# A list scheduler's duration table and waiting terms set anew, in a hybrid attention and convolution layer on eight cores

**Profile.** How to read it: one execution, slowest core, us unless ns; L and a number is a source line. 1 busy time by engine, 2 the same in 40 slices (tenths; PEclk the granted TensorE clock), 3 DMA queues, 4 the chain that set the end, 5 groups by cost and what they waited for, 6 DMA issues and landing times.

```text
span 999.6 us, 20521 instructions; the slowest of 8 cores (992.8 to 999.6 us)
## 1 busy us (share of the span) xinstructions
PE 870.9 (87%) x5228; PEld 468.8 (47%) x5228; DVE 765.2 (77%) x986; ACT 729.1 (73%) x1380; POOL 242.3 (24%) x283
## 2 busy tenths in 40 slices
PE   1788978989868888799888999988999999999977
PEld 1345635544456555555444644543444444444423
DVE  1957776566685799868989788888999687877876
ACT  3474674857647788788989799888898686886846
POOL 3000000000065684624544350440403002000200
PEclk9889998999987999899999899999999999999989
DMA  9972002007063422420222000001900013042302
GB/s 208 191 160 64 1 21 66 1 1 112 17 107 64 86 44 43 75 54 2 43 86 42 3 2 2 1 2 22 172 10 1 1 54 127 22 158 85 96 1 84
DMA packets 16525, 58.26 MB, mean 58 GB/s; under 512 B 2464, under 2 KB 2592, under 8 KB 13472
## 3 DMA queue, kind: packets, MB, share of 16 engines
q0 software_dynamic: 5328, 29.13, 17.0%
q1 hardware_dynamic: 11088, 27.83, 8.3%
HBM read 77.70 MB, written 8.39 MB: 86 GB/s over the span
## 4 chain that ended last, share of the span: by engine, by line
PE 56%; DVE 19%; issue 10%; ACT 9%; POOL 3%; DMA 1%; SPq 1%; DVEq 1%; ACTq 0%; POOLq 0%
DVE racc L1314 11%; PE bk L857 7%; PE bk L1004 7%; PE bk L1006 7%; PE bk L1017 6%; PE bk L868 6%; PE bk L1046 5%; PE bk L1073 4%; PE bk L962 4%; PE bk L963 3%; POOL pt L1617 2%; ACT pt L1260 2%; DVE xh L1317 2%; PE bk L1084 1%; PE bk L894 1%
## 5 line engine op out<-in xcount | busy, mean ns | idle before, releaser
L1260 ACT ACTIVATE pt<-bk,rstdk 128x512 bf16<-128x512 f32 (+3 forms) x640 | 366.1, 624 | 59.3 <-PE bk L1006 28.2
L1314 DVE TENSOR_TENSOR racc<-racc,pt 128x1024 f32<-128x1024 f32 (+3 forms) x304 | 344.5, 1133 | 54.6 <-POOL pt L1617 21.4
L1004 PE MATMUL bk<-QpT,KcT 128*128 128x512 bf16 (+3 forms) x640 | 222.1, 351 | 16.0 <-ACT pt L1260 11.6
L1006 PE MATMUL bk<-QrT,KrT 128*128 128x512 bf16 (+3 forms) x640 | 221.9, 351 | 0.0
L1617 POOL TENSOR_TENSOR pt<-pt,maskb 128x256 bf16<-128x256 bf16 x128 | 135.7, 1074 | 269.8 <-ACT pt L1260 269.3
L1017 PE MATMUL bk<-pt,Vp 128*128 128x512 bf16 (+3 forms) x640 | 187.9, 349 | 7.8 <-POOL pt L1617 7.2
L1004 PEld LDWEIGHTS bk<-QpT,KcT 128*128 128x128 bf16 x640 | 62.7, 98 | 96.8 <-issue 53.8
L1017 PEld LDWEIGHTS bk<-pt,Vp 128*128 128x128 bf16 x640 | 61.7, 98 | 72.7 <-issue 15.8
L962 PE MATMUL bk<-w_kv,xk 128*128 128x192 bf16 x512 | 87.5, 266 | 2.7 <-ACT cst L1211 1.8
L963 PE MATMUL bk<-xk 128*128 128x128 bf16 x512 | 85.9, 235 | 0.0
L1006 PEld LDWEIGHTS bk<-QrT,KrT 128*128 128x128 bf16 x640 | 62.9, 98 | 45.0 <-issue 1.4
(11 more groups left out here) (185 smaller groups left out, 1378.0 us busy)
## 6 DMA issues: line engine op xcount, KB each, us to landing
xk<-x_kvT POOLq DMA_DIRECT2D x16, 1024.0 KB, 9.7
xo<-x_ownT SPq DMA_DIRECT2D x32, 260.0 KB, 3.4
outT<-outst SPq DMA_DIRECT2D x32, 256.0 KB, 2.0
x<-x_resT SPq DMA_DIRECT2D x3, 2048.0 KB, 9.3
s_w_o<-w_o POOLq DMA_DIRECT2D x1, 2048.0 KB, 16.6
s_w_plg<-w_plg POOLq DMA_DIRECT2D x1, 2048.0 KB, 28.5
x1z<-x_resT SPq DMA_DIRECT2D x1, 1536.0 KB, 7.0
posq_i<-pos_own SPq DMA_DIRECT2D x1, 1024.0 KB, 11.6
```

Source lines behind the costliest of these rows:

```text
L1004: pe.matmul(ps[:, c0:512], lhsT=KcT[:, kb * 128:(kb + 1) * 128], rhs=QpT[a][:, h, c0:512], start=True, stop=False)
L1006: pe.matmul(ps[:, c0:512], lhsT=KrT[:, kb * 128:(kb + 1) * 128], rhs=QrT[a][:, h, c0:512], start=False, stop=True).then_inc(*sig("s", a, b))
L1260: act.activation(out=pt[:, b % NPT, c0:512], in_=bank("S", a, b)[:, c0:512], func=AF.Exp, scale=rstdk[:, kb, h:h + 1], bias=0.0).then_inc( ...
L1314: return dve.tensor_tensor(out=out_, in0=a, in1=b, op=op)
```

**Timings so far.**

- median of 3 runs: 1001.21 us (998.73 to 1013.79)
- profiled execution, span of its slowest core: 999.6 us
- spans of the eight cores: 992.8 to 999.6 us
- mean granted TensorE clock, both dies: 0.952 and 0.953
- busy: TensorE, VectorE, ScalarE, GpSimd: 870.9, 765.2, 729.1, 242.3 us
- chain that ended last: TensorE 56%, VectorE 19%, issue 10%, ScalarE 9%

**Reference program.**

```python
h = rms_norm(x, g_in)
c_q, c_kv, k_pe, z_a, cb, cc, cx, z_c = jnp.split(h @ w_in, splits, axis=-1)
q  = (rms_norm(c_q, g_cq) @ w_uq)           # 4 heads x 192
kv = (rms_norm(c_kv, g_ckv) @ w_ukv)        # 4 heads x (128 key + 128 value)
k  = concat([k_nope, k_pe for every head])
q, k = rms_norm(q, g_q), rms_norm(k, g_k)   # then rope on the last 64
o_attn = causal_block_attention(q, k, v)
y_attn = rms_norm(o_attn * silu(z_a), g_oa)
u = causal_depthwise_conv(cc * cx, conv_w)
y_conv = rms_norm(cb * u * silu(z_c), g_oc)
x = x + concat([y_attn, y_conv]) @ w_o
gate = sigmoid(rms_norm(x, g_pl) @ w_plg)
return x + gate * (p_i @ w_pl)
```

**Patch.** No instruction is added, dropped or resized, and no condition between steps is touched. The planner's numbers change: the duration of most steps in `WORK`, the engine factors in `PACE`, the time after which a result counts as ready (`LAG`, 0.2 to 0.320508), the time of one load (`LOAD`, 5.8 to 5.85663), and the waiting term of each flow, which moves from the calls of `Flow` to the table `REST`. Terms that differ from before: `uk` 0 to -0.54314, `trq` 0.5 to 0.119491, `kvw` 2.0 to 1.73, `kvs` 0 to 1.22, `end` 0 to 0.24607, `wc` 0.5 to 1.29695. What comes out is another order of the same steps, and other banks. Some durations move far: `xs` squares 0.64 to 0.08 and its rows 0.75 to 0.44 or 0.86, the first product of `za` 1.75 to 0.93, all VectorE parts of `kv` up by about a half.

```diff
--- before.py
+++ after.py
@@ -118,34 +118,41 @@
 
 
 PE, ACT, DVE, POOL = range(4)
-PACE = {PE: 0.97, ACT: 0.92, DVE: 0.95, POOL: 1.0}
-X, ROW, ADD = {ACT: 0.64}, {DVE: 0.75}, {DVE: 0.69}
+PACE = {PE: 1.003, ACT: 0.92, DVE: 0.917, POOL: 1.019}
+ADD = {DVE: 0.69}
 WORK = {"uk": [{DVE: 1.6, PE: 1.3}, {DVE: 0.4}],
-        "trq": [{DVE: 4.0}, {DVE: 4.0}, {DVE: 4.0}, {ACT: 4.6}, {DVE: 1.2}],
+        "trq": [{DVE: 4}] * 3 + [{ACT: 4.6}, {DVE: 1.2}],
         "kvw": [{DVE: 2.2}],
-        "xs": [X] * 8 + [{PE: 1.85}, {ACT: 0.8}, {ACT: 0.65}] + [ROW] * 8,
-        "za": [{PE: 1.75}, {ACT: 0.6}, {ACT: 0.63}, {ACT: 0.63}, ADD],
-        "cq": [{PE: 3.5}, {ACT: 1.2}, {PE: 0.45}, {ACT: 0.6}, {ACT: 0.63}, {DVE: 1.5}],
-        "q": [{PE: 0.9}, {ACT: 1.2, DVE: 0.7}, {PE: 0.65, DVE: 0.6}, {ACT: 0.6}, {ACT: 0.63}, ADD, ADD],
-        "cv": [{PE: 1.85}, {PE: 1.85, ACT: 0.4}, {PE: 1.75, ACT: 0.4, DVE: 0.43}, {PE: 1.75, ACT: 0.6, DVE: 0.43},
-               {ACT: 1.35}, {ACT: 0.63, DVE: 0.75}, ROW, ADD, ADD, ADD, {ACT: 0.63}, {PE: 0.22}],
-        "cn": [{ACT: 0.6}, {ACT: 0.64}] + [ROW] * 4,
-        "xkl": [{POOL: 0.6}, {POOL: 1.2}],
+        "xs": [{ACT: 0.08}] * 8 + [{PE: 1.96}, {ACT: 0.67}, {ACT: 0.54}, {DVE: 0.44}, {DVE: 0.44}, {DVE: 0.86}] + [{DVE: 0.44}] * 5,
+        "za": [{PE: 0.93}, {ACT: 0.6}, {ACT: 0.63}, {ACT: 0.63}, {DVE: 0.69}],
+        "cq": [{PE: 3.01}, {ACT: 1.2}, {PE: 0.39}, {ACT: 0.6}, {ACT: 0.63}, {DVE: 1.5}],
+        "q": [{PE: 0.9}, {ACT: 1.2, DVE: 0.7}, {PE: 0.65, DVE: 0.6}, {ACT: 0.6}, {ACT: 0.63}, {DVE: 0.69}, {DVE: 0.37}],
+        "cv": [{PE: 1.85}, {PE: 1.85, ACT: 0.4}, {PE: 1.75, ACT: 0.4, DVE: 0.43}, {PE: 1.75, ACT: 0.6,
+               DVE: 0.43}, {ACT: 1.35}, {ACT: 0.63, DVE: 0.75}, {DVE: 0.38}] + [{DVE: 0.69}] * 3 +
+               [{ACT: 0.63}, {PE: 0.22}],
+        "cn": [{ACT: 0.59}, {ACT: 0.63}] + [{DVE: 0.38}] * 4,
+        "xkl": [{POOL: 0.47}, {POOL: 0.94}],
         "kvs": [{}],
-        "kv": [{PE: 1.15}, {PE: 1.15}, {PE: 1.15, ACT: 0.55}, {PE: 1.15}, {ACT: 0.55, DVE: 0.69, POOL: 0.6},
-               {ACT: 0.9, DVE: 0.69, POOL: 0.85}, {ACT: 0.2, DVE: 1.0}, {ACT: 0.2, POOL: 0.83}, {DVE: 0.35, POOL: 1.0},
-               {ACT: 0.2, POOL: 0.8}, {ACT: 0.2}, {DVE: 0.95, POOL: 1.41}, {PE: 0.25, POOL: 0.58}, {ACT: 0.55},
-               {PE: 0.43}, {PE: 0.25, ACT: 1.2}, {PE: 0.43, DVE: 0.55}, {PE: 0.35, ACT: 1.2}, {PE: 0.35}, {DVE: 0.2},
-               {ACT: 0.2}, {ACT: 0.2}],
-        "trk": [{DVE: 0.7}, {DVE: 0.4}, {DVE: 0.4}] + [{DVE: 1.0}] * 5 + [{}, {ACT: 3.6}],
-        "oe": [{ACT: 0.6, DVE: 0.69}, {PE: 1.1}, {ACT: 0.6, PE: 0.22}, {ACT: 0.64}, ADD, ADD],
-        "yn": [{ACT: 1.26}, {ACT: 1.26, PE: 0.43}, {PE: 0.43}, {ACT: 0.6}, {ACT: 0.64}] + [ROW] * 4,
+        "kv": [{PE: 1.15}, {PE: 1.15}, {PE: 1.15, ACT: 0.44}, {PE: 1.15}, {ACT: 0.44, DVE: 1.02, POOL:
+               0.6}, {ACT: 0.71, DVE: 1.02, POOL: 0.85}, {ACT: 0.16, DVE: 1.48}, {ACT: 0.16, POOL:
+               0.83}, {DVE: 0.52, POOL: 1}, {ACT: 0.16, POOL: 0.8}, {ACT: 0.16}, {DVE: 1.4, POOL: 1.41},
+               {PE: 0.25, POOL: 0.58}, {ACT: 0.44}, {PE: 0.43}, {PE: 0.25, ACT: 0.95}, {PE: 0.4, DVE:
+               0.81}, {PE: 0.35, ACT: 0.95}, {PE: 0.35}, {DVE: 0.3}, {ACT: 0.16}, {ACT: 0.16}],
+        "trk": [{DVE: 0.7}, {DVE: 0.4}, {DVE: 0.4}] + [{DVE: 1}] * 5 + [{}, {ACT: 5.46}],
+        "oe": [{ACT: 0.6, DVE: 0.69}, {PE: 1.1}, {ACT: 0.6, PE: 0.22}, {ACT: 0.64}, {DVE: 0.45}, {DVE: 0.69}],
+        "yn": [{ACT: 1.26}, {ACT: 1.26, PE: 0.52}, {PE: 0.43}, {ACT: 0.6}, {ACT: 0.64}] + [{DVE: 0.38}]
+               * 3 + [{DVE: 0.43}],
         "epw": [{POOL: 2.4}],
-        "wo": [{PE: 0.88}, {PE: 0.88}, ADD, {ACT: 0.63}],
-        "wc": [{PE: 0.88}, ADD],
-        "rn": [{PE: 1.75}, {ACT: 0.6}, {ACT: 0.64}] + [ROW] * 8,
-        "pg": [{PE: 0.88}, {PE: 0.88}, {}, {ACT: 0.6}, {ACT: 0.63}, {ACT: 0.63, PE: 0.45}, ADD, ADD, {}],
-        "s": [{}], "e": [{}], "k": [{POOL: 1.1}], "v": [{}], "r": [{}]}
+        "wo": [{PE: 0.63}, {PE: 0.63}, {DVE: 0.73}, {ACT: 0.63}],
+        "wc": [{PE: 0.56}, {DVE: 0.69}],
+        "rn": [{PE: 1.63}, {ACT: 0.6}, {ACT: 0.64}] + [{DVE: 0.38}] * 8,
+        "pg": [{PE: 0.88}, {PE: 0.88}, {}, {ACT: 0.6}, {ACT: 0.63}, {ACT: 0.63, PE: 0.45}, {DVE: 0.69},
+               {DVE: 0.69}, {}],
+        "s": [{}],
+        "e": [{}],
+        "k": [{POOL: 1.1}],
+        "v": [{}],
+        "r": [{}]}
 STEPS = {kind: len(work) for kind, work in WORK.items()}
 
 
@@ -438,8 +445,11 @@
 
 
 RS = 1
-LAG = 0.2
-LOAD = 5.8
+REST = {"xs": 0, "uk": -0.54314, "trq": 0.119491, "kvw": 1.73, "cn": 0, "cv": 0, "q": 0, "za": 0, "xkl": 0,
+        "kvs": 1.22, "trk": 1, "kv": 0.3, "end": 0.24607, "s": 0.3, "e": 0.3, "k": 0, "r": 0.3, "v": 0.3,
+        "epw": 0, "wc": 1.29695, "out": 0}
+LAG = 0.320508
+LOAD = 5.85663
 
 
 class Course:
@@ -529,22 +539,26 @@
                         (("cv", 0, 2), 2, 1), (("cv", 0, 2), 3, 1), (("za", 0, 2), 0, 1)):
         course.land(item, 0.0, n * LOAD, st)
     course.land(("kvw", 0, 0), 0.0, 0.0)
-    first = [Flow([("xs", m, 0) for m in range(NM)], 1), Flow([("uk", 0, 0)], 1), Flow([("trq", 0, 0)], 1, 0.5),
-             Flow([("kvw", 0, 0)], 1, 2.0), Flow([("cn", m, 0) for m in range(NM)], 1),
-             Flow([("cv", m, j) for m in range(NM) for j in range(4)], 3, 0.0, 3),
-             Flow([x for m in range(NM) for x in [("cq", m, 0)] + [("q", m, h) for h in range(4)]], 2, 0.0, 3),
-             Flow([("za", m, j) for m in range(NM) for j in range(4)], 1, 0.0, 2),
-             Flow([("xkl", 0, 0)], 1), Flow([("kvs", 0, 0)], 1)]
-    keys = [Flow([("trk", q, 0) for q in range(4)], 1, 1.0), Flow([("kv", G, 0) for G in range(NG)], 3, 0.3, 2)]
-    ends = Flow([x for m in range(NM) for x in [("oe", m, h) for h in range(4)] + [("yn", m, 0)]], 1)
+    def flow(name, items, live, banks=0):
+        return Flow(items, live, REST[name], banks)
+
+    first = [flow("xs", [("xs", m, 0) for m in range(NM)], 1), flow("uk", [("uk", 0, 0)], 1),
+             flow("trq", [("trq", 0, 0)], 1), flow("kvw", [("kvw", 0, 0)], 1),
+             flow("cn", [("cn", m, 0) for m in range(NM)], 1),
+             flow("cv", [("cv", m, j) for m in range(NM) for j in range(4)], 3, 3),
+             flow("q", [x for m in range(NM) for x in [("cq", m, 0)] + [("q", m, h) for h in range(4)]], 2, 3),
+             flow("za", [("za", m, j) for m in range(NM) for j in range(4)], 1, 2),
+             flow("xkl", [("xkl", 0, 0)], 1), flow("kvs", [("kvs", 0, 0)], 1)]
+    keys = [flow("trk", [("trk", q, 0) for q in range(4)], 1), flow("kv", [("kv", G, 0) for G in range(NG)], 3, 2)]
+    ends = flow("end", [x for m in range(NM) for x in [("oe", m, h) for h in range(4)] + [("yn", m, 0)]], 1)
     tiles = [(m, tile_no(m, h, kb)) for m in range(NM) for h in range(4) for kb in range(key_blocks(m))]
-    attention = [Flow([("s", m, it) for m, it in tiles], 1, 0.3), Flow([("e", m, it) for m, it in tiles], 1, 0.3),
-                 Flow([("k", m, it) for m, it in tiles if block_of(m, it) >= 16 * m and it % 2 == 0], 1),
-                 Flow([("r", m, it) for m, it in tiles if it % 2 == 0], 1, 0.3),
-                 Flow([("v", m, it) for m, it in tiles], 1, 0.3)]
-    outputs = [Flow([("epw", 0, 0)], 1), Flow([("wc", 3, d) for d in range(8)], 2, 0.5),
-               Flow([x for m in range(NM) for x in [("wo", m, d) for d in range(8)] + [("rn", m, 0)] +
-                     [("pg", m, d) for d in range(8)]], 3)]
+    attention = [flow("s", [("s", m, it) for m, it in tiles], 1), flow("e", [("e", m, it) for m, it in tiles], 1),
+                 flow("k", [("k", m, it) for m, it in tiles if block_of(m, it) >= 16 * m and it % 2 == 0], 1),
+                 flow("r", [("r", m, it) for m, it in tiles if it % 2 == 0], 1),
+                 flow("v", [("v", m, it) for m, it in tiles], 1)]
+    outputs = [flow("epw", [("epw", 0, 0)], 1), flow("wc", [("wc", 3, d) for d in range(8)], 2),
+               flow("out", [x for m in range(NM) for x in [("wo", m, d) for d in range(8)] + [("rn", m, 0)] +
+                            [("pg", m, d) for d in range(8)]], 3)]
     course.run(first + keys, (("kv", 0, 0), 15))
     line.common = (5, 6, 7)
     course.run(attention + [ends] + first + keys + outputs, (("yn", 3, 0), 0))
```

**Effect.** Change in run time: -4.4%.

| | before | after |
|---|---|---|
| median | 1000.62 us (998.73 to 1013.79) | 957.01 us (955.82 to 974.89) |
| ratio, with its 95% interval | | 0.9555 (0.9516 to 0.9595) |
| spans of the eight cores | 992.8 to 999.6 us | 950.7 to 954.3 us |
| mean granted clock of TensorE, core 3 | 0.952 | 0.972 |

The change takes 44 us, nearly four times what was forecast.

What follows compares the result with a forecast made beforehand. The prediction took TensorE to bound the kernel, with VectorE the second limit. From 1001 us it took off 15 (12 idle time, 3 clock) and added 3 for late VectorE steps: 989 us, range 975 to 1004.

Steps and rivals of the forecast that it cites:

- TensorE's rests bound what an order can win: Whole kernel: no work moves in or out, so only TensorE's idle time and the clock with it can be won.
- a fifth of the rests between 200 and 800 us would be won, 12 us: TensorE from 200 to 800 us: about 60 us idle, of which a fifth, 12 us, was put as gain.
- the higher clock would give 3 us: TensorE: where the gaps close, a higher clock was to gain 3 us.
- an input row of 0.752 us, planned at 0.40, would make VectorE late and cost TensorE 3 us: After the first window: VectorE 0.35 us late in some 24 steps, 8 us, of which some 3 may reach TensorE.
- VectorE's raised durations in the key groups would give it room: Key groups: VectorE's durations go from 0.69 to 1.02, so the planner spreads its steps and starts them with more room.
- The wait that the prediction named: TensorE's longest named wait before the change, for the values' VectorE step: 8.9 us in four times.
- underrated steps pile up, cost 8 us and a new wait of the same size, and slow it to 1010 us: Rival: underrated steps ahead of VectorE's attention steps hold TensorE; 8 us plus an equal wait, no gain, 1010 us; no chance given.

**Why the prediction had the right direction and a quarter of the size.**

**The main cause.** The new order of the same instructions leaves TensorE fewer rests, and the engine gets a higher clock with them. With the new order in the projections of the queries' own positions (the first 270 us) alone the kernel took 984 us, with the new order behind them alone 972, with both 957, where the kernel before took 1000: 16 and 28 us, which add up. On one core TensorE is idle for 22 us less (128.7 to 106.3), and its busy time is 24.5 us shorter for the same matmuls, at a mean granted clock of 0.972 for 0.952. In the own projections most of the gain has one cause: the input normalisation of windows 2 and 3 (the last two of the four windows of 512 positions, 0 to 3) is done earlier, so that TensorE's products no longer wait for its rows. With these steps alone moved back the kernel took 970 us, 13 more. For the 28 us behind them the runs go down to one entry of the table, the durations of the steps that project the keys in groups (18 us), and not to a step.

**That TensorE's rests bound what an order can win: right.** Nothing in the instructions changed, and VectorE's multiply of an input row took 0.750 us for 0.752. The whole gain of that core, 46.9 us, is TensorE's shorter rests (22.4) and its shorter busy time (24.5).

**That a fifth of the rests between 200 and 800 us would be won, 12 us, and nothing ahead of 200 us: the size came out near by luck, the stretch was too short.** TensorE's idle time between 200 and 800 us fell from 64.7 to 50.7 us, 14 us; but the fifth had no row behind it. The sum put everything ahead of 200 us at nothing without a reason, and the own projections gave 16 to 17 us, as the run with their order alone shows; at 200 us the changed kernel is already 73 matmuls ahead (915 for 842).

**That the higher clock would give 3 us: undersized, and the largest miss.** TensorE's busy time fell by 24.5 us. In the stage from the first to the last key product, which went from 366.3 to 344.1 us, 15.9 of the 22.2 us are busy time and only 6.3 idle time. By estimate from the granted clock, 0.94 to 0.97 over 307 us of busy time is about 10 us, and 0.93 to 0.95 over 206 us in the own projections another 4; over the whole span the clock can have given at most 21 us, and what shortens the busy time by the rest is not shown. The prediction took the clock as a small extra of the closed gaps, and busy time gave as much as the gaps did. A row shows the cost of the lower clock level: right after its waits for window 2's normalisation, in a stretch of 9.5 us with a granted clock of 0.57, TensorE took 1.94 us for eight products that it had done in 1.05. The Trainium skill, TensorE: Matmul & The Clock Gate, Part 1, says that activity is what releases the engine's clock gate. The trace agrees in direction: from 113 to 172 us the changed kernel keeps TensorE busy for 56.1 of 59 us at a clock of 1.00, while the kernel before, over nearly as many matmuls of the own projections (344 for 348, 132 to 212 us), had 63.8 of 80 us at 0.90.

**That an input row of 0.752 us, planned at 0.40, would make VectorE late and cost TensorE 3 us: wrong in the sign.** The prediction compared the row with the duration times the engine's factor and left out LAG, which the planner adds after every step of an item before the next one. A chain of rows is planned at 0.44 x 0.917 + 0.32 = 0.72 us each, by the old numbers at 0.75 x 0.95 + 0.2 = 0.91, and a row takes 0.75. For the squares on ScalarE it is 0.08 x 0.92 + 0.32 = 0.39 for 0.79, where they take 0.63. So the new entry was nearer the truth for the rows as a chain and further off for the squares, and it made the planner begin the normalisation of windows 2 and 3 earlier. VectorE is behind the plan all the same: in the changed kernel it makes the rows of window 3 by turns with other steps, and they start 1.0 to 1.9 us apart. But TensorE has other products in that time. With this entry alone put back for the own projections the kernel took 978 us, 21 more; they then ended at 277 us, later than before the change (270), but the old durations meet the new LAG there (1.01 us a row), a mixture that neither kernel has. With the normalisation of the last two windows alone moved back to its old lead the kernel took 970 us, 13 more. The normalisation of a window gates all of its products. For windows 2 and 3 it ended in the old order right at the first of them, and TensorE waited 5.4 us for rows in seven waits, at a lower clock about those of window 2; in the new order it ends with 3 and 5 products still to cover it, and the waits are gone. For window 1 the lead went the other way, from 7 products to none, and the cost there is a wait of 1.2 us.

**That VectorE's raised durations in the key groups would give it room: right, and undersized.** With that entry alone put back the kernel took 976 us, some 18 more, the key stage was back at 363.6 us, and VectorE's three longest waits there, which had fallen from 32.0 to 18.7 us, were back at 30.8. The wait that the prediction named, TensorE's for the values' VectorE step, fell from 8.9 to 4.3 us and was 6.0 with the entry put back; the longest one then was for VectorE's copy of the rotary keys, 8.9 us for 3.4 in the changed kernel. But the entry doesn't act alone. The new durations and waiting terms with the old engine factors and LAG made the kernel slower than before (ratio 1.006, with the own projections' gain in it); the new factors and LAG with the old durations gave 2 to 5 us of the 26 that the order behind the own projections adds to theirs; all together gave the 26. A greedy planner turns the numbers into one order out of many, and these were good as a set. With LAG at 0.33 in place of 0.3205 behind the own projections some 6 us were gone again.

**That underrated steps pile up, cost 8 us and a new wait of the same size, and slow it to 1010 us: did not come about here** (by these terms the sum would be 1017 us). But an order as bad lay close by: with the new durations and the old engine factors and LAG behind the own projections it took 1009 us, from what cause is open.

**Still open:** which placement behind the own projections makes the 26 us. The runs show the entry and the waits that go with it, not a single step that could be moved by hand as the normalisation could. The PSUM banks are handed out anew with every order, so no run holds the order and the banks apart; nor was any run made with the waiting terms or the time of a load alone. Nor is it shown why what follows the last key projection, late attention with the tail, gained 9 us; there, work moved from one into the other (151 to 219 matmuls in the tail), and TensorE's idle time in both together fell from 29.9 to 22.7 us.

**What to carry to other kernels.**

In a planner, what counts is how a duration, a factor and a lag act together on a chain of steps: work out the planned spacing before calling one of them wrong. The step that gates a whole stage (here an input's normalisation) should end with products of the stage before still to run, and this can be counted in the order itself: 3 and 5 steps left for none, at two of the windows, were worth over 10 us. The count has to be read with the trace, as a third window lost its lead of 7 and waited only 1.2 us. When a table is set anew, expect the order to jump: splice orders at a stage's end to see which stage gained. The same order of a stage came out within 2 us in the key groups here and within 7 in the own projections, so a gain of a few us in a stage needs more than one splice.

**What the runs showed of the hardware that had not been expected.**

Half of the gain of a pure reordering came as shorter busy time, 24.5 of 46.9 us on one core: the same matmuls were busy for 870.9 us before and 846.4 after, at a mean granted clock of 0.952 and 0.972. By estimate from the clock, 14 to 21 us of it are the clock's. And the length of the stage with the key groups, once in its new order, hardly depends on what ran before it: it took 344.1, 344.6, 343.7, 342.9 and 344.3 us behind four different orders of the own projections and ahead of two different ends. In its old order it took 366.3 us behind one and 360.8 behind another.
